# Moving the late buffers of a decoder kernel from byte 0 to byte 128 of a 256-byte line

## What was changed

The start of the buffers from `MK` on is moved: before, it was rounded up to the next multiple of 128 bytes, which by the sizes of the buffers ahead of it falls on a multiple of 256; after, it is rounded up to the next byte that lies 128 behind a multiple of 256. All buffers that follow move by 128 bytes. Nothing else differs.

```diff
-            def at_line(self, bytes_in=0):
-                self.at += (bytes_in - self.at) % 128
+            def at_line(self, bytes_in=0, line=128):
+                self.at += (bytes_in - self.at) % line
...
         SC = main("state_scale", [P, TILES])
-        main.at_line()
+        main.at_line(128, 256)
         mk_at = main.at
         MK = main("mem_keys", [P, 2, 2, T])
```

## The program it belongs to

```python
def swiglu(x, w_gate_up, w_down):
    gate, up = jnp.split(x @ w_gate_up, 2, axis=-1)
    return (jax.nn.silu(gate) * up) @ w_down

def moe_swiglu(x, w_router, w_gate_up, w_down):
    logits = _f32(x @ w_router)
    top_logits, top_idx = lax.top_k(logits, TOP_K)
    top_w = jax.nn.softmax(top_logits, axis=-1)
    combine = jnp.sum(jax.nn.one_hot(top_idx, N_EXPERTS, dtype=jnp.float32) * top_w[..., None], axis=-2).astype(x.dtype)
    y = jnp.zeros_like(x)
    for e in range(N_EXPERTS):
        y = y + combine[..., e:e + 1] * swiglu(x, w_gate_up[e], w_down[e])
    return y
```

## The kernel as it stood

| | before |
|---|---|
| median of 3 runs | 1435.83 us (1432.74 to 1436.83) |
| profiled execution: its time, its span | 1431.96 us, 1430.2 us |
| PE (TensorE matmul) busy | 1388.9 us, 97% |
| PEld (weight load) busy | 1171.9 us, 82% |
| DVE (VectorE) busy | 1074.6 us, 75% |
| ACT (ScalarE) busy | 858.5 us, 60% |
| POOL busy | 90.0 us, 6% |
| HBM traffic over the span | 248 GB/s |
| chain that ended last | PE 55% of the span, of which line 750 has 54% |

### Its profile

How to read it: one execution, slowest core, us unless ns; L and a number is a source line. 1 busy time by engine, 2 the same in 40 slices (tenths; PEclk the granted TensorE clock), 3 DMA queues, 4 the chain that set the end, 5 groups by cost and what they waited for, 6 DMA issues and landing times.

```text
span 1430.2 us, 22336 instructions
## 1 busy us (share of the span) xinstructions
PE 1388.9 (97%) x8333; PEld 1171.9 (82%) x8333; DVE 1074.6 (75%) x1233; ACT 858.5 (60%) x993; POOL 90.0 (6%) x126
## 2 busy tenths in 40 slices
PE   7999999999999999999999999999999999999995
PEld 7887788899997987878888888888888888888884
DVE  4477766755556642598888888898888888888987
ACT  4654444344443446367777777767777777767772
POOL 1353021000000003000000000000000000000000
PEclk9999999999999999999999999999999999999998
DMA  9530015776543510779899999999999999999991
GB/s 307 158 119 30 2 56 159 223 223 182 177 147 104 177 60 2 236 249 365 285 366 366 311 366 364 313 367 336 338 368 308 366 366 310 366 366 312 366 359 61
DMA packets 293712, 355.20 MB, mean 248 GB/s; under 512 B 7116, under 2 KB 266250, under 8 KB 293642
## 3 DMA queue, kind: packets, MB, share of 16 engines
q1 hardware_dynamic: 293642, 354.25, 74.2%
HBM read 353.17 MB, written 1.05 MB: 248 GB/s over the span
## 4 chain that ended last, share of the span: by engine, by line
PE 55%; DVE 1%; issue 0%; ACT 0%; DVEq 0%
PE bank L750 54%; PE bank L1407 1%; DVE bn L2242 0%; DVE x_tok L2260 0%; DVE x_tok L2494 0%; DVE x_tok L2265 0%; PE bank L1365 0%; DVE out_lo L2417 0%; ACT out_hi L1838 0%; DVE exp_ht_lo L1924 0%; DVE exp_h L2451 0%; ACT exp_ht_hi L1462 0%; DVE mean_var L2249 0%; DVE variance_eps L2251 0%; DVEq L2486 0%
## 5 line engine op out<-in xcount | busy, mean ns | idle before, releaser
L2347 DVE TENSOR_TENSOR exp_w_lo<-raw,exp_w_hi 128x2048 fp32r<-128x2048 f32 x264 | 599.8, 2290 | 72.7 <-ACT exp_w_hi L1462 70.7
L1462 ACT ACTIVATE exp_w_hi<-raw 128x2048 fp32r<-128x2048 f32 x264 | 498.8, 1911 | 19.1 <-PE bank L750 19.1
L750 PE MATMUL bank<-exp_w_hi,gathered_hi 128*128 128x512 f32 x704 | 285.6, 406 | 0.0
L750 PE MATMUL bank<-exp_w_lo,gathered_hi 128*128 128x512 f32 x704 | 277.5, 394 | 0.0
L750 PE MATMUL bank<-exp_w_hi,gathered_lo 128*128 128x512 f32 x704 | 277.4, 394 | 0.0
L1919 DVE TENSOR_TENSOR w_lo<-raw,w_hi 128x1024 fp32r<-128x1024 f32 x132 | 157.5, 1228 | 53.7 <-ACT w_hi L1462 53.2
L750 PEld LDWEIGHTS bank<-exp_w_hi,gathered_lo 128*128 128x128 f32 x704 | 132.5, 188 | 31.4
L750 PEld LDWEIGHTS bank<-exp_w_lo,gathered_hi 128*128 128x128 f32 x704 | 133.1, 189 | 27.0
L750 PEld LDWEIGHTS bank<-exp_w_hi,gathered_hi 128*128 128x128 f32 x704 | 132.5, 188 | 27.0
L750 PE MATMUL bank<-w_hi,operand_hi 128*128 128x256 f32 x528 | 149.2, 283 | 3.0 <-DVE x_tok L2235 1.6
L1462 ACT ACTIVATE w_hi<-raw 128x1024 fp32r<-128x1024 f32 x132 | 133.4, 1054 | 25.0 <-PE bank L750 20.1
(11 more groups left out here) (344 smaller groups left out, 1948.0 us busy)
## 6 DMA issues: line engine op xcount, KB each, us to landing
raw<-in_exp_gate_up SPq DMA_DIRECT2D x176, 1024.0 KB, 9.5
raw<-in_exp_down SPq DMA_DIRECT2D x88, 1024.0 KB, 11.5
raw<-in_ffn_gate_up SPq DMA_DIRECT2D x44, 512.0 KB, 5.2
raw<-in_a_w_in_first SPq DMA_DIRECT2D x11, 1024.0 KB, 5.4
raw<-in_ffn_down SPq DMA_DIRECT2D x22, 512.0 KB, 6.3
raw<-in_w_o SPq DMA_DIRECT2D x8, 1024.0 KB, 5.1
raw<-in_w_kv_shared SPq DMA_DIRECT2D x6, 1024.0 KB, 5.0
raw<-in_mem_kv SPq DMA_DIRECT2D x4, 1024.0 KB, 10.0
```

Source lines behind the costliest of these rows:

```text
L750: return nc.tensor.matmul(out, lhsT, rhs, start=start, stop=stop, skip_group_check=True)
L1462: return nc.scalar.activation(out, in_, ACT.Copy)
L2347: v.tensor_tensor(MWL[:, RING_AT[r], :], RAW[:, at:at + MPIECE], MWH[:, RING_AT[r], :].bitcast(F32), ALU.subtract).then_inc(lo_done, 1)
```

## A guess before measuring

The prediction took TensorE (PE), busy without a gap in the expert passes, as the bound. Gains of 10.6 us (gate-and-up) and 1 us (dense down), less 1 us for DMA, gave 1435.8 - 10.6 = 1425.2 us, range 1417 to 1437.

## Measured

Run time stayed within half a per cent, down by 0.49%.

| | before | after |
|---|---|---|
| median | 1432.98 us (12 runs) | 1426.87 us (12 runs) |
| ratio, 95% interval | | 0.9951 [0.9937, 0.9964] |
| profiled span | 1430.2 us | 1422.8 us |
| PE, PEld busy | 1388.9, 1171.9 us | 1381.6, 1173.4 us |
| DVE, ACT, POOL busy | 1074.6, 858.5, 90.0 us | 1074.5, 859.2, 90.0 us |

The median of before is here that of all its 12 runs, 2.9 us under the one of 3 runs above. The kernel became 0.5% faster, and only PE's busy time moved by more than 2 us. Every engine has the same instructions in the same order.

A forecast was written before the change was run, and what follows sets the result against it.

The forecast's parts named there:

- That the address sets a matmul's pace: Expert passes: operand start addresses set the step, 227 ns with the stationary block at 128, 233 ns at 0.
- The rival: Expert passes: gate-and-up matmuls are slower for a non-address reason; time stays about 1436 us; 0.19 for within 0.3%.
- The size in the passes: Expert passes: 2112 gate-and-up matmuls each give back about 5 ns, 10.6 us in all (6 to 13).
- The dense layer: Dense layer: 264 down matmuls, stationary block moved from 0 to 128, gain 4 ns each, 1 us.
- The microsecond for the DMA: DMA, nearly always busy at 346 GB/s: shorter passes ask for over 350, so 1 us is taken off the gain.
- The strongest way to a slower kernel: Expert passes: gathered blocks and streamed weights share a residue and collide, 6 ns more per matmul, 1448 us; slower: 0.07.

## Afterwards

### Why the prediction was nearly right, and where it was off

**The main cause.** The changed kernel took 1426.87 us instead of 1432.98 us because the 2112 gate-and-up matmuls of the expert passes, which follow each other without a gap, step (from start to start) at 227 instead of 232 ns (medians) once the block of gathered rows that PE loads as stationary begins at the same byte modulo 256 as the expert weights that it streams. The passes shrank from 797.65 to 788.63 us. With the gathered rows alone moved, they took 788.88 us and the kernel 1423.57 us against 1434.54 us; with everything but the gathered rows moved, 797.11 us and 1434.06 us, no gain. With the gathered rows left alone and both the streamed weights and the stationary operand of the down matmuls put at a multiple of 256, the passes took 789.18 us: not the value 128 but the equality matters. With only the weights moved, fast and slow changed places: gate-and-up steps fell to 227 ns, down steps rose from 227 to 232 ns.

**That the address sets a matmul's pace** was read from two kinds of matmul that streamed the same buffers at 227 and 233 ns. Right. The prediction compared the two kinds by the stationary block's own byte modulo 256, with both at 128 as the remedy; the runs show that it is the distance to the streamed operand. The rival, that gate-and-up matmuls are slower for another reason, such as their switch between pieces of weights, falls: with only the weights moved they ran the same sequence at 227 ns.

**The size in the passes** was forecast at 5 ns for each of 2112 matmuls, 10.6 us, and measured 9.0 us. The 1952 steps between two gathered matmuls gave 8.0 us, 4.1 ns each. The gain was uneven: in the runs that follow down matmuls a step became 6.3 ns shorter. In the runs that follow the two transposes of a tile it became 1.9 ns shorter, since about six of their steps lie at 224 to 236 ns in the changed kernel too before they reach 227.

**The dense layer** is the step that failed. The prediction put it as "the 264 dense down matmuls at 4 ns add 1 us". Their steps did become 0.8 us shorter in all, but those of the dense layer's gate-and-up matmuls, of which neither operand had moved, became 2.1 us longer: the layer went from 179.46 to 180.62 us. These matmuls stream 256 columns, their operand lies 64 bytes off the weights, and they have two rhythms, 113 and 118 ns a step. Which one they are in depends on what ran ahead. Behind down matmuls whose operands lie at different bytes modulo 256 they fell into 113, behind down matmuls with both at the same byte into 118, until two transposes broke the run. With the stationary operand of the dense down matmuls alone moved the layer took 180.34 us, most of the loss by itself.

**The microsecond for the DMA** was wrong as well. The prediction took it off because shorter passes ask for more than the 346 GB/s of before. The DMA went up to 350 GB/s, and PE waited for no weights in the passes: its one wait of more than 0.3 us there was 1.1 us for `exp_h`, made by VectorE, in the first tile (0.9 us before). By stages the forecast was 1.6 us too high for the passes, 2.2 us for the dense layer (1 us gained instead of 1.2 us lost) and 1 us too low for the DMA: 7.8 us instead of 10.6, which lies in the 5.2 to 9.0 us that the interval of the ratio makes of 1433 us. That the forecast of 1425 us came within 2 us of the measured 1426.87 us is in part luck: it started from a median of 1435.8 us, 2.9 us above that of the 12 runs, and took off 10.6 us where the two medians differ by 6.1 us.

**The strongest way to a slower kernel**, a collision of two reads that begin at the same byte modulo 256, is refuted: equal bytes are the fast case. A slower placement does exist: with the gathered rows 64 bytes off the weights the steps took 234 ns and the kernel was 0.28% slower than before.

**What doesn't belong to the change.** The stick-breaking stage was 1.5 us longer in the profiled execution (37.30 against 35.78 us). It was 35.78 us again in a kernel in which its buffers had moved too, and 39.9 us in two in which they hadn't. It follows how long PE is granted the lower of its two clock levels after an idle stretch: from 540 to 545 us the mean granted clock was 0.92 before, 0.66 in the changed kernel and 0.50 in the two kernels with 39.9 us.

What stays open is the mechanism. That the weight load and the streamed read get in each other's way inside the memory fits all runs, but no run separates it from an effect in PE's own sequencing; it is argued, not shown. Why a rhythm outlasts the matmuls that started it is open too.

### What to carry to other kernels

Where matmuls with a weight load each run without gaps, compare the steps between starts (not only the durations) of kinds that stream the same thing, and lay stationary and streamed operands at the same byte modulo 256: here that was worth 4 to 5 ns in 232. Distances of 0, 64 and 128 bytes were measured, all with blocks of 128x128 in fp32r. Move one pair at a time and read each stage by itself, because the rhythm of one kind carries into the next: moving the gathered rows alone kept the dense layer 1.2 us shorter than moving all late buffers did.

### What the runs showed of the hardware

- A matmul of 512 columns with its own weight load stepped at 227 ns with stationary and streamed operand at equal residues modulo 256 (0 and 0, 128 and 128), 232 ns (median; 233 in the mean of unbroken runs) at a distance of 128 bytes in either direction, and 234 ns (mean) at 64. The weight load itself took 188 ns in all of them. The single steps form patterns: 226 and 227 ns at equal residues, 231 and 236 by turns at 64 bytes, and at 128 bytes a cycle such as 232, 231, 232, 228, 230, 232, 241. The Trainium skill, page "TensorE: Matmul & The Clock Gate", section "Back-to-back issue gap", gives 512 columns an isolated step of about 216 ns, and about 131 ns in a sustained stream of weight loads and matmuls. These traces agree with neither: the smallest steady step in them is 227 ns, and the measurement decides.
- The Trainium skill, page "SBUF — State Buffer", section "Who interferes with whom", says that PE reads the streamed and the loaded operand through two independent ports. From independent ports alone one would expect the distance between the two addresses not to matter; in these traces it changes the step by up to 7 ns, and the measurement decides. Whether the ports or something else make the difference, no run here shows.
- Matmuls of 256 columns at a distance of 64 bytes held either of two steady rhythms, depending on the matmuls ahead of them: 118 ns through a whole run of 24, or 113 ns from about the fourth step of the run to its end.
